# Two PSUM banks in turn for the experts on slots, doubled gather steps, and a one-row bias load, in a fused two-block transformer kernel

**Profiler page.** How to read it: one execution, slowest core, us unless ns; L and a number is a source line. 1 busy time by engine, 2 the same in 40 slices (tenths; PEclk the granted TensorE clock), 3 DMA queues, 4 the chain that set the end, 5 groups by cost and what they waited for, 6 DMA issues and landing times.

```text
span 1701.7 us, 20482 instructions
## 1 busy us (share of the span) xinstructions
PE 1550.7 (91%) x7312; PEld 1232.9 (72%) x7312; DVE 1208.7 (71%) x1632; ACT 905.6 (53%) x1216; POOL 135.1 (8%) x133
## 2 busy tenths in 40 slices
PE   7999999999999999999899998999789878888775
PEld 5777778888877877778777876787667766765553
DVE  5787677767775887777678776656675666777776
ACT  5644764644435535774534543465344556766664
POOL 0470000000000660000000000000000000000000
PEclk9999999999999999999999998999899989988897
DMA  7444343676674534334776674433244556667871
GB/s 290 171 148 149 124 149 132 250 268 243 239 267 161 174 131 145 141 129 151 280 265 223 255 272 144 149 117 107 99 155 154 185 186 222 243 230 268 296 288 59
DMA packets 45442, 325.88 MB, mean 192 GB/s; under 512 B 5280, under 2 KB 5408, under 8 KB 6688
## 3 DMA queue, kind: packets, MB, share of 16 engines
q1 hardware_dynamic: 38304, 278.94, 45.9%
q0 software_dynamic: 4608, 33.56, 5.0%
q10 hardware_dynamic: 2432, 12.10, 1.9%
HBM read 323.53 MB, written 1.05 MB: 191 GB/s over the span
## 4 chain that ended last, share of the span: by engine, by line
PE 50%; issue 32%; DVE 12%; ACT 5%; DMA 0%; ACTq 0%; POOL 0%; DVEq 0%; POOLq 0%
PE PS L199 48%; DVE PR L231 4%; DVE w_lo L220 2%; PE PS L204 2%; ACT w_hi L213 2%; ACT S L213 1%; DVE PR L220 1%; ACT L213 1%; DVE S L220 1%; DVE h_lo L220 1%; DVE at_lo L220 0%; ACT a_hi L213 0%; DMA cact<-c 0%; DVE S L251 0%; DVE X L220 0%
## 5 line engine op out<-in xcount | busy, mean ns | idle before, releaser
L220 DVE TENSOR_TENSOR w_lo<-stage,w_hi 128x1024 fp32r<-128x1024 f32 x532 | 656.1, 1249 | 343.0 <-ACT w_hi L213 341.2
L213 ACT ACTIVATE w_hi<-stage 128x1024 fp32r<-128x1024 f32 x532 | 555.5, 1056 | 564.3 <-PE PS L199 563.3
L199 PE MATMUL PS<-w_hi,a_hi 128*128 128x512 f32 x1040 | 420.2, 404 | 12.4 <-DVE w_lo L220 6.6
L199 PE MATMUL PS<-w_lo,a_hi 128*128 128x512 f32 x1040 | 408.5, 393 | 0.0
L199 PE MATMUL PS<-w_hi,a_lo 128*128 128x512 f32 x1040 | 408.3, 393 | 0.0
L199 PEld LDWEIGHTS PS<-w_hi,a_hi 128*128 128x128 f32 x1040 | 197.0, 189 | 61.2 <-issue 10.4
L199 PEld LDWEIGHTS PS<-w_hi,a_lo 128*128 128x128 f32 x1040 | 196.8, 189 | 42.8
L199 PEld LDWEIGHTS PS<-w_lo,a_hi 128*128 128x128 f32 x1040 | 196.9, 189 | 38.8 <-issue 1.0
L199 PE MATMUL PS<-w_hi,pack 128*128 128x512 f32 (+1 forms) x248 | 112.7, 470 | 55.4 <-DVE PR L220 41.7
L199 PE MATMUL PS<-w_hi,h_hi 128*128 128x512 f32 (+1 forms) x340 | 137.4, 404 | 5.3 <-issue 4.3
L199 PE MATMUL PS<-w_lo,h_hi 128*128 128x512 f32 (+1 forms) x340 | 133.5, 393 | 0.0
(11 more groups left out here) (253 smaller groups left out, 1881.9 us busy)
## 6 DMA issues: line engine op xcount, KB each, us to landing
stage<-wall SPq DMA_DIRECT2D x170, 1024.0 KB, 4.9
stage<-wexp SPq DMA_DIRECT2D x96, 1024.0 KB, 4.9
PR<-wada POOLq DMA_DIRECT2D x32, 1024.0 KB, 10.0
G<-gate_b ACTq DMA_DIRECT2D x2, 1536.0 KB, 8.7
G<-rows ACTq DMA_DIRECT2D x1, 2048.0 KB, 12.7
lsm<-small ACTq DMA_DIRECT2D x3, 563.0 KB, 3.3
X<-x_in ACTq DMA_DIRECT2D x1, 1024.0 KB, 5.0
PR<-rows ACTq DMA_DIRECT2D x1, 1024.0 KB, 4.7
```

Of the source, the lines that this page charges most:

```text
L199: ins = self.e.matmul(out, lhsT, rhs, start=start, stop=stop, skip_group_check=True)
L213: self.tell(self.e.activation(out, in_, func, **kw), sem, chain)
L220: self.tell(self.e.tensor_tensor(out, a, b, op), sem, chain)
```

**Starting point.**

- median of 3 runs: 1701.2 us (1700.56 to 1701.78)
- the profiled execution: 1705.11 us; its span 1701.7 us
- PE busy: 1550.7 us (91%), 7312 matmuls
- DVE busy: 1208.7 us (71%)
- ACT busy: 905.6 us (53%)
- POOL busy: 135.1 us (8%)
- largest DVE group: `w_lo<-stage,w_hi`, 532 of 1249 ns
- largest ACT group: `w_hi<-stage`, 532 of 1056 ns
- DMA: 325.88 MB, mean 192 GB/s
- `G<-rows` (row biases): one issue of 2048 KB, 12.7 us to landing

**Reference program.**

```python
# per token: the best of 4 groups, then the best 2 of its 8 experts
for e in range(N_EXPERTS):                      # 32
    hid = jax.nn.silu(t @ w_gate[e]) * (t @ w_up[e])      # 1024 -> 256
    out = out + combine[:, e:e + 1] * (hid @ w_down[e])   # 256 -> 1024
```

**Patch.** Three parts, all in the diff below. (1) The experts on slots use banks 4 and 6 in turn (`product_bank`); the turned form goes to the same bank as that expert's product. `up_halves_pe` no longer waits for the previous expert's turned values, but for the gather steps that lay in its own bank two experts before. (2) Gather steps become twice as large (38 in place of 70), each filling a whole bank of 512 columns. The first 12 stand at places 0, 2 and 4 of experts 1 to 4 in bank 7. The other 26 stand at places 4 and 5, in the bank that the expert i has just left, after its turned values were read: two per expert for 5 to 9 and 12 to 14, one for 10, 11 and 15 to 22. The waits on `step_read` and `step_done` are per doubled step; ACT and DVE do two instructions where they did one. (3) POOL fills the 4096 columns with zeros (in `layer_pool`, ahead of `norm_pool` and `ff_pool`), ACT loads the row biases into partition 0 alone, DVE starts the sum of parts 8 to 15 from them, and `ada_rows_dve` becomes a copy.

```diff
-STEPS = [(n, kind, k) for n in range(len(PACKS)) for kind, count in (("cols", KD), ("rows", blocks_in(n)), ("weights", 1))
+
+STEPS = [(n, kind, k) for n in range(len(PACKS)) for kind, count in (("cols", KD // 2), ("rows", blocks_in(n) // 2), ("weights", 1))
...
+STEP_AT = [(1 + s // 3, 2 * (s % 3)) for s in range(EARLY)]
+STEP_AT += [(WHOLE + n, place) for n, count in enumerate([2] * 5 + [1] * 2 + [2] * 3 + [1] * 8) for place in (4, 5)[:count]]
 def steps_at(i, place):
...
+    return [s for s, at in enumerate(STEP_AT) if at == (i, place)]
...
                 v.wait_ge(f"ld_ada{k // 4}", 16 * (j + 1))
-                if k == 0:
+                if k == 0 and j >= FF_CHUNKS:
+                    v.wait_ge("ld_rows", 16)
+                    v.stt(ada_acc, src, cact[:, 0:1], ada_rows[:, j - FF_CHUNKS, :], ALU.mult, ALU.add)
+                elif k == 0:
                     v.ts(ada_acc, src, cact[:, 0:1], None, ALU.mult)
...
-                v.wait_ge("ld_rows", 16)
-                v.tt(row, PS[:, 7, :], row, ALU.add, sem="rows_added")
+                v.copy(row, PS[:, 7, :], sem="rows_added")
...
-                a.wait_ge("br_sum", 4 * DEPTH)
-                a.e.dma_start(Gf[:, 0:4 * D], rows2[0:1, 0:4 * D].broadcast_to([P, 4 * D])).then_inc(sems["ld_rows"], 16)
+                a.wait_ge("rows_zeroed", 1)
+                a.e.dma_start(Gf[0:1, 0:4 * D], rows2[0:1, 0:4 * D]).then_inc(sems["ld_rows"], 16)
...
+            if l + 1 == DEPTH:
+
+                g.wait_ge("br_sum", 4 * DEPTH)
+                g.fill(Gf[:, 0:4 * D], 0.0, sem="rows_zeroed")
...
+        def product_bank(i):
+
+            return 4 if i < WHOLE or (i - WHOLE) % 2 == 0 else 6
+
+        def step_bank(s):
+            return 7 if s < EARLY else product_bank(STEP_AT[s][0])
+
+        def step_area(s, x):
+
+            return PS[:, step_bank(s), x * PACK:(x + 1) * PACK]
...
-                if s not in (0, EARLY):
+                if s >= EARLY:
+
+                    p.wait_ge("hid_lo", HID_BASE + i + 1)
+                if s:
                     p.wait_ge(*step_read(s - 1))
...
-                    p.wait_ge("pack_lo", KD * n + 2 * h + 2)
-                    if i > WHOLE:
-
-                        if slots_of(i - 1) == P:
-                            p.wait_ge("hid_lo", HID_BASE + i)
-                        else:
-                            p.wait_ge("ex_hid", hidden_before(i))
+                    p.wait_ge("pack_lo", KD // 2 * n + h + 1)
+                    for s in (s for place in range(6) for s in steps_at(i - 2, place)):
+
+                        p.wait_ge(*step_read(s))
...
         def turn_bank(i):
-
-            return 6 if i < WHOLE else 4
+            return 6 if i < WHOLE else product_bank(i)
```

More of the change, by code:

```diff
@@ L254, with fill @@
 class Gp(Line):
+    def fill(self, out, v, sem=None):
+        self.in_turn()
+        self.tell(self.e.memset(out, v), sem)
     def tt(self, out, a, b, op, sem=None):
@@ L2316, in steps_pe @@
                 p.wait_ge("vs_lo", 2)
-                if s not in (0, EARLY):
+                if s >= EARLY:
+                    p.wait_ge("hid_lo", HID_BASE + i + 1)
+                if s:
                     p.wait_ge(*step_read(s - 1))
                 if kind == "cols":
-                    todo = [(half, t) for t in range(NT) for half in (xs_hi, xs_lo)]
-                    for m, (half, t) in enumerate(todo):
+                    todo = [(x, half, t) for x in range(2) for t in range(NT) for half in (xs_hi, xs_lo)]
+                    for m, (x, half, t) in enumerate(todo):
                         cols = slot_cols(n, t) if PACKS[n][0] > 32 else slot_cols(n, t)[:, :, 0, :]
-                        p.mm(area_view(n, s), half[:, t, k * P:(k + 1) * P], cols, m == 0, m == len(todo) - 1,
+                        p.mm(area_view(n, s, x), half[:, t, (2 * k + x) * P:(2 * k + x + 1) * P], cols, m % 4 == 0, m % 4 == 3,
                              sem="step_done" if m == len(todo) - 1 else None)
                 elif kind == "rows":
-                    for t in range(NT):
-                        p.turn(area[:, tok(t)], r32(onehot[:, t, k * P:(k + 1) * P]), ident, sem="step_done" if t else None)
+                    for x in range(2):
+                        for t in range(NT):
+                            b = 2 * k + x
+                            p.turn(step_area(s, x)[:, tok(t)], r32(onehot[:, t, b * P:(b + 1) * P]), ident,
+                                   sem="step_done" if x and t else None)
                 else:
@@ L2342, in steps_act @@
                 n, kind, k = STEPS[s]
-                if kind == "cols":
+                if kind != "weights":
                     a.wait_ge("step_done", s + 1)
-                    a.act(pack_view(n, k, 0), area_view(n, s), ACT.Identity, bias=cond[:, 16 + k:17 + k], sem="pack_hi")
-                elif kind == "rows":
-                    a.wait_ge("step_done", s + 1)
-                    a.act(slot_rows[n][:, k, :], step_area(s), sem="ot_copied")
+                for x in range(2):
+                    last = x == 1
+                    if kind == "cols":
+                        a.act(pack_view(n, 2 * k + x, 0), area_view(n, s, x), ACT.Identity, bias=cond[:, 16 + 2 * k + x:17 + 2 * k + x],
+                              sem="pack_hi" if last else None)
+                    elif kind == "rows":
+                        a.act(slot_rows[n][:, 2 * k + x, :], step_area(s, x), sem="ot_copied" if last else None)
         def steps_dve(v, i, place):
@@ L2406, in up_halves_pe @@
         def up_halves_pe(p, i):
-            c = slots_of(i)
+            c, bank = slots_of(i), product_bank(i)
             for h in range(KD // 2):
@@ L2439, in up_halves_pe @@
                         both = packs[n % 3][:, kt, r * P:(r + 1) * P]
-                        todo += [(PS[:, 4, :], both, wh, first, False), (PS[:, 4, :], both, wl, False, last)]
+                        todo += [(PS[:, bank, :], both, wh, first, False), (PS[:, bank, :], both, wl, False, last)]
                     else:
                         both = packs[n % 3][:, kt, r * 64:(r + 1) * 64]
-                        todo += [(PS[0:64, 4, :], both, wh, first, False), (PS[0:64, 4, :], both, wl, False, last)]
+                        todo += [(PS[0:64, bank, :], both, wh, first, False), (PS[0:64, bank, :], both, wl, False, last)]
                 for m, (out_, x, w, s0, s1) in enumerate(todo):
@@ L2514, in block_sum_pe @@
             rows, last = full_rows(i), i == EXPERTS - 1
[L2515 removed]
+            p.wait_ge("ot_copied", count_to(STEPS.index((n, "rows", b // 2)), "rows"))
             for nh in range(2):
```

38 lines of the change are left out of this document (16 added, 22 removed).

**Estimate beforehand.** It took a ring of DVE, PE (first up half) and ACT as the bound. Terms summed to 49.5 us less, 44.5 after a 5 us allowance: profiled 1705.1 to 1660.6, less 3.9 over the median, said 1657; range 1644 to 1682.

**Effect.** The edit saved 2.6% of the run time.

The changed kernel takes 1657.4 us (median of 4 runs, 1654.6 to 1660.5) against 1701.5 (4 runs, 1700.6 to 1703.3): a ratio of 0.974, with a 95% interval from 0.9716 to 0.9764. The forecast was 1657, with a range of 1644 to 1682. The total came out as forecast; the terms under it did not, and the experiments are about that.

The account below looks back on a forecast made before the run.

Parts of the forecast that it names:

- The main mechanism: Experts on slots: PE's wait moves from its bank to DVE's backlog; only part of 55 us comes back.
- Experts 5 to 9: Stretch of experts with two gather steps each: 52.8 us against 68.1, 15.3 less, the largest term.
- the first up half leaves the ring: Slot experts: up halves follow the turn at once, outside the DVE, PE, ACT cycle; a pair takes 18.8 us, was 21.67.
- 9 to 17: Stretch of experts 9 to 17: 99.5 us against 103.7, 4.2 less; 9, 12 and 13 cost 3.7 extra each, plus half clock.
- allowance of 5 us for hand-offs: Taken off the summed gain: 0.2 us for each of 25 experts, since the cycles assumed every hand-off at its shortest.
- Experts 1 to 4: PE's 2.4 us of idle in 77.0, short waits for a step's forerunner, would go: 2.4 us less.
- The end: At expert 30, one ring fewer of DVE, PE and ACT waiting on each other: 0.9 us less.
- Row biases: Conditioning, part 8: without the broadcast 4.7 us return, larger first sums cost 1.6; 3.1 us less.
- The gain is half eaten: Rival: transfers hold last-stretch experts at 10.5 us, or half clock hits two-step experts; some 1670, both 1682; chance 0.22.
- All of the idle comes back: Rival: all 55 us of PE's waits, and the half clock with them, are regained, 1610 us; chance 0.10.
- It doesn't do what it says: Rival: the `step_read` wait holds PE as long as before; 1699 only if the last stretches fail too; chance 0.04.
- Half clock everywhere: Rival: waits before nearly every expert's down halves keep PE at 1.2 GHz; 91 us more, 1786; chance 0.04.

Follow-up runs that it names:

- the first execution: The first profiled execution of the changed kernel, itself unaltered; the kernel measured 1657.4 us, ratio 0.974 to the kernel before.
- the second: The changed kernel run again, unaltered, on the chip of later experiments, and profiled: 1659.4 us, ratio 0.9741 to the kernel before.
- The kernel with one bank: The changed kernel with all expert products in bank 4, doubled gather steps in bank 6 from expert 5, old up-half wait: 1711.7 us, ratio 1.0052 to the kernel before.
- both moves: Changed kernel with block sums behind the up products and, on 64 or 32 slots, first weight split before the hidden-slot copy: 1632.5 us; again, 1631.1 us.

**Why the prediction was right in the sum and wrong in its terms.**

- **The main mechanism held.** PE's waits for the slot product are gone, waits for `w_lo` ahead of the down products took their place, and the cycle became that of DVE's backlog: a clean pair takes the 18.8 us of the working. Experts 5 to 9 came to 53.1 us against 52.8, with the clock at 1.00. One by one they took 13.6, 14.2, 12.8 and 12.5 us where 13.6, 13.4, 12.2 and 13.6 were worked out, so a part of that fit is errors that cancel.
- **The step that failed** is "the first up half leaves the ring". It left the ring of `ex_hid` only. ACT's next split waits for the first up half to release its buffer, and ahead of that stand eight small products and, once per block, eight sums, which the working counted as PE time that "fits inside", at full clock. At half clock they don't: cycles 22, 26 and 28 cost 12.5 us more than due. Moving the sums, and nothing else, took away the slow cycles and 9.5 us, so this is shown. Why PE was at half clock in these three cycles and at full clock in others with the same sums is open.
- **9 to 17 was over-costed.** The working adds up to 14.1 us for expert 9, 16.1 for 12 and 13.3 for 13, the experts with two cols steps; they took 13.0, 14.0 and 12.1, the others of this stretch within 0.3 of the working. Half clock had been put in at 1.0 each. In the first execution it did not come, in the second it did, for 3.5 us. The term had the right size for one execution and was not due in the other. The 3.7 us of the second step are also added up wrongly: the terms named give 12.1 us, not 12.3, so 3.5 each, 0.6 us less in the three experts together. The rest, about 1 us, was not taken apart. PE's wait for the second step was 2.6 us (1.65 in expert 12) where "near 3" was written.
- **The allowance of 5 us for hand-offs** was meant for something else. A clean pair takes the 18.8 us that it has with every hand-off at its shortest, so nothing was due for them. (The allowance came from rows 6, where seven cycles add up to 75.6 us, not the 75.0 written, so 0.29 each and not 0.37.) What stood in its place is in the main the balance of two errors: 11.4 us too much in the last two stretches, 5.0 too little in 9 to 17. That the sum hit is therefore luck in part: without the allowance the terms gave 49.5 less, and 44.9 were found from the feed-forward part on.
- **Experts 1 to 4** gave 4.1 instead of 2.4. PE is busy all 77 us, so the 2.4 came as worked out. From the `h_lo` of expert 1 to that of expert 4 the time fell by 3.3 us (61.94 to 58.66) and from there to the `h_lo` of expert 5 another 0.8; what gave the 1.7 beyond PE's idle time was not taken apart. The kernel with one bank has the same 95.7 us, so it comes from the early steps and not from the second bank.
- **The end** was put at 0.9 less and is 0.4 more. It was one ring shorter in the working, but there was little to take away: in that place PE had waited only 0.5 us for the slot product before, and the cycle of expert 30 took 8.8 us then and 9.1 now, at full clock both times. Moving the sums brings it to 7.7 in the one profile, so the sums are likely the cause here too.
- **Row biases**: the wait for `wada` went as said, and PE's stall behind it. The 3.1 us are not shown: the ten runs of that part alone end at 2.9 us, just short of them, and why the shorter stretch before expert 0 does not appear in the time is open. The fill was bounded by 8.3 to 15.2 us from rows of other instructions and took 3.52: the choice of 0 for its cost was right, both bounds were far too high.
- **The rivals.** *The gain is half eaten* by transfers at 10.5 us for an expert: no, with both moves an expert of the last stretch takes 8.5 us at 357 GB/s. *All of the idle comes back:* no, 35.0 us of waits are left. *It doesn't do what it says:* no, the 41.7 us for the slot product are gone. *Half clock everywhere:* no, the clock rose, from 0.87 to 1.00 in 5 to 9, from 0.93 to 0.98 in 9 to 17 and from 0.88 to 0.92 in 17 to 23, and stayed in 23 to 30 (0.87, now 0.86). What did happen was a small piece of it, in the place where the sums stand. The rule named in the prediction (the Trainium skill, TensorE: Matmul & The Clock Gate, "Part 1: The HAM clock gate (the "warmup" mystery)") has idle time as what sends PE down; rows 1522.69 to 1533.84 above agree with that. But waits of 2.62 us before the second steps of experts 9 and 13 left PE at 1.00 in one execution, so more of them did not mean a lower clock on the whole.

**What to carry to other kernels.**

A second buffer takes an engine out of one ring; list the other rings in which the same instruction stands (here the release of the split buffers) and work each out at the slow clock too, with everything that is queued ahead of it. Work that nobody waits for, such as the block sums, belongs behind the instruction that releases others, and a split that is ready belongs ahead of a wait: two such moves of a few lines brought 26 us on top of the change's 44. And where a change needs room (here the bank of the gather steps), run it without the gain to see the price: the kernel with one bank was 9 us slower on the whole, 11 us in the stretches from expert 5 to 17. When a limit has been taken away, look at who still waits and not only at busy shares: the queues were at 0.95 in both last stretches, and only in one did anybody wait for them.

**What the runs showed that was not expected.**

- A `memset` of 128 x 4096 f32 on POOL took 3.52 us, 0.86 ns a column; its `tensor_tensor` of 512 columns takes 1.04 us and more. The DVE subtraction beside the fill (two inputs in SBUF, at 795.55) took 1.22 us, like those around it at 1.23. The Trainium skill (SBUF — State Buffer, "Who interferes with whom") expects that, since the fill reads nothing; this trace agrees, for one instruction.
- Executions of the same kernel follow PE's mean granted clock. Block sums moved: 1637.9, 1642.2, 1647.6 and 1650.3 us of span at 0.984, 0.979, 0.974 and 0.973. Short waits of 1 to 3 us sometimes send PE to 1.2 GHz and sometimes don't, in the same place of the same program, so one profile of such a stretch can be 3 to 5 us off either way (9 to 17: 94.6 and 97.9; 17 to 23: 63.7 and 59.7 us).
- A low half of 512 columns takes 0.69 us and one of 1024 takes 1.22: half the columns are 57% of the time. In a row their ends overlap a little: six of 1024 take 6.90 us, 1.15 each.
- The weight transfers reached 374 GB/s at a share of 0.96 over 57 us, at which an expert's three units (3.15 MB) take 8.4 us; the best version with the full work takes 8.5 in the last stretch. The one with half of `w_lo` left out takes 8.2 there: 374 GB/s over 57.1 us are 21.4 MB, the weights of 6.8 experts, and the seventh's rest had been loaded ahead. The single windows at 410 GB/s did not hold over a stretch.
